# Two weight slots of each gate and up chunk get their low halves from an accumulating transfer

**Trace summary.** The page is one execution under the profiler, slowest core; times in us unless marked ns, Lnnn a source line. Parts: engine busy times, 40 slices in busy tenths (PEclk is TensorE's granted clock), DMA queues, the critical chain, the costliest instruction groups (busy, mean ns, idle before and its releaser), DMA issues.

```text
span 2591.4 us, 34224 instructions
## 1 busy us (share of the span) xinstructions
PE 2562.1 (99%) x13659; PEld 2103.4 (81%) x13659; DVE 1954.8 (75%) x2311; ACT 1339.8 (52%) x1568; POOL 189.2 (7%) x346
## 2 busy tenths in 40 slices
PE   8999999999999999999999999999999999999998
PEld 7888888888888777878788888888888888888887
DVE  6888888887767796959666766555668888888876
ACT  5555555555556366446455544433455455555554
POOL 2000000000000011010001112000100000000000
PEclk9999999999999999999999999999999999999999
DMA  6767676667776575656488779643767677766655
GB/s 213 232 210 242 210 236 218 217 208 228 216 210 195 184 228 159 179 165 181 146 280 257 252 245 281 201 155 130 239 190 230 222 226 225 227 219 218 210 201 175
DMA packets 278576, 548.21 MB, mean 212 GB/s; under 512 B 25020, under 2 KB 35424, under 8 KB 278032
## 3 DMA queue, kind: packets, MB, share of 16 engines
q1 hardware_dynamic: 253904, 478.60, 58.3%
q0 software_dynamic: 24192, 66.89, 8.8%
q10 hardware_dynamic: 320, 0.53, 0.1%
HBM read 508.15 MB, written 37.77 MB: 211 GB/s over the span
## 4 chain that ended last, share of the span: by engine, by line
PE 86%; DVE 8%; ACT 3%; DMA 2%; issue 1%; POOL 0%; SPq 0%; DVEq 0%; ACTq 0%; POOLq 0%
PE pp L794 14%; PE pp L795 14%; PE pp L796 14%; PE pp L415 11%; PE pp L416 11%; PE pp L417 11%; DVE wlo L376 2%; PE pa L794 1%; PE pb L796 1%; PE pb L795 1%; PE pb L794 1%; PE pa L795 1%; PE pa L796 1%; ACT whi L371 1%; DMA raw<-in_ffn_w_up 1%
## 5 line engine op out<-in xcount | busy, mean ns | idle before, releaser
L376 DVE TENSOR_TENSOR wlo<-raw,whi 128x1024 fp32r<-128x1024 f32 (+1 forms) x764 | 919.6, 1216 | 345.9 <-ACT whi L371 326.2
L371 ACT ACTIVATE whi<-raw 128x1024 fp32r<-128x1024 f32 (+1 forms) x764 | 798.0, 1053 | 626.5 <-PE pp L417 438.1
L794 PE MATMUL pp<-whi,xhi 128*128 128x512 f32 x1040 | 404.6, 389 | 0.0
L795 PE MATMUL pp<-whi,xlo 128*128 128x512 f32 x1040 | 404.6, 389 | 0.0
L796 PE MATMUL pp<-wlo,xhi 128*128 128x512 f32 x1040 | 404.6, 389 | 0.0
L415 PE MATMUL pp<-whi,xhi 128*128 128x512 f32 (+1 forms) x928 | 370.6, 399 | 0.7 <-DVE xlo L533 0.7
L417 PE MATMUL pp<-wlo,xhi 128*128 128x512 f32 (+1 forms) x928 | 359.6, 388 | 0.1
L416 PE MATMUL pp<-whi,xlo 128*128 128x512 f32 (+1 forms) x928 | 359.6, 387 | 0.0
L847 ACT ACTIVATE whi<-tw 128x1024 fp32r<-128x1024 f32 x124 | 131.6, 1062 | 276.3 <-PE pp L796 131.6
L794 PEld LDWEIGHTS pp<-whi,xhi 128*128 128x128 f32 x1040 | 195.2, 188 | 40.7
L796 PEld LDWEIGHTS pp<-wlo,xhi 128*128 128x128 f32 x1040 | 195.2, 188 | 40.6
(11 more groups left out here) (528 smaller groups left out, 3669.7 us busy)
## 6 DMA issues: line engine op xcount, KB each, us to landing
raw<-in_ffn_w_gate SPq DMA_DIRECT2D x176, 512.0 KB, 4.3
raw<-in_ffn_w_up SPq DMA_DIRECT2D x176, 512.0 KB, 4.7
raw<-in_ffn_w_down SPq DMA_DIRECT2D x176, 512.0 KB, 4.6
raw<-in_w_in SPq DMA_DIRECT2D x144, 512.0 KB, 4.3
hid_dram<-hid_t POOLq DMA_DIRECT2D x43, 512.0 KB, 5.0
xq<-hid_dram POOLq DMA_DIRECT2D x156, 128.0 KB, 3.8
raw<-in_w_lift SPq DMA_DIRECT2D x32, 512.0 KB, 5.9
raw<-in_w_out SPq DMA_DIRECT2D x32, 512.0 KB, 5.1
```

The source lines that it names most:

```text
L371: nc.scalar.activation(whi[:, s, :, 0:width], raw[:, r % RING, :, 0:width], ACT.Copy).then_inc(whi_ready, 1)
L376: nc.vector.tensor_tensor(wlo[:, s, :, 0:width], raw[:, r % RING, :, 0:width], whi[:, s, :, 0:width].bitcast(F32), ALU.subtract).then_inc( ...
L794: nc.tensor.matmul(out, a_hi, whi[:, s, block, :], start=start, stop=False)
L795: nc.tensor.matmul(out, a_lo, whi[:, s, block, :], start=False, stop=False)
```

**Old kernel.**

| what | value |
|---|---|
| time, median of 3 runs | 2595.72 us (2595.5 to 2599.13) |
| span of the profiled execution | 2591.4 us |
| TensorE busy (PE) | 2562.1 us, 99% |
| VectorE busy (DVE) | 1954.8 us, 75% |
| ScalarE busy (ACT) | 1339.8 us, 52% |
| GpSimd busy (POOL) | 189.2 us, 7% |
| mean granted TensorE clock | 0.999 |

**Computes.**

```python
def _swiglu_ffn(x, norm_g, w_gate, w_up, w_down):
    h = _rmsnorm(x, norm_g)
    return (jax.nn.silu(h @ w_gate) * (h @ w_up)) @ w_down
h = h + 0.5 * _swiglu_ffn(h, ffn1_norm[l], ffn1_w_gate[l], ffn1_w_up[l], ffn1_w_down[l])
# ... the mixing branches and the attention to memory ...
h = h + 0.5 * _swiglu_ffn(h, ffn2_norm[l], ffn2_w_gate[l], ffn2_w_up[l], ffn2_w_down[l])
```

**Modification.** In chunks 1 to 10 of both blocks, for the plain slots t = 7 and t = 11, ScalarE first writes minus the rounded weights into `wlo`, then makes `whi` as before. GpSimd then issues a transfer that adds `raw` onto `wlo`. VectorE skips these 40 subtractions. Whoever waits for such a low half (TensorE, and the load that uses the `raw` buffer next) waits for the transfer's end. `ident_ready` and `consts_ready` become one semaphore, with its counts changed to match.

```diff
+LO_ADDED = (7, 11)
...
+        def wait_lo(eng, n):
+
+            if n in ADDED:
+                eng.wait_ge(sem("lo_added"), 16 * (ADDED[n] + 1))
+            else:
+                eng.wait_ge(wlo_ready, n + 1 - sum(a < n for a in ADDED))
+
         def raw_free(sp, r):
             if r >= RING:
-                sp.wait_ge(wlo_ready, freed_by[r - RING] + 1)
+                wait_lo(sp, freed_by[r - RING])
...
+        def less_hi(act, w):
+
+            s, n, r = slot_of(w, 0)
+            act.wait_ge(*loaded(r))
+            act.wait_ge(slot_used, n - RING + 1)
+            nc.scalar.activation(wlo[:, s, :, :], raw[:, r % RING, :, :], ACT.Copy, scale=-1.0)
+
+        def add_raw(pool, w):
+
+            s, n, r = slot_of(w, 0)
+            pool.wait_ge(whi_ready, n + 1)
+            nc.gpsimd.dma_start(wlo[:, s, :, :].bitcast(F32), raw[:, r % RING, :, :], accum_op=ALU.add).then_inc(sem("lo_added"), 16)
...
             for i in range(NFC):
                 hidden_out(pool, tag, i)
+                if i + 1 in SEVEN:
+                    for t in LO_ADDED:
+                        add_raw(pool, prods[tag + "gu"][2 * i + 2]["pair"]["plain"][t][2])
...
-            pe.wait_ge(wlo_ready, n + 1)
+            wait_lo(pe, n)
...
                 for t, (_, _, w, _) in enumerate(pair["plain"]):
+                    if w in ADDED:
+                        less_hi(act, w)
                     split_hi(act, w, 0)
...
-                    split_lo(dve, w, 0)
+                    if w not in ADDED:
+                        split_lo(dve, w, 0)
```

More of the change, by code:

```diff
@@ L253, in count_marks, with added_slots @@
     return [{name: n + 1 for n, name in enumerate(marks)} for marks in (sums, acts, banks)]
+def added_slots(prods):
+    return [prods[tag + "gu"][2 * i]["pair"]["plain"][t][2] for tag in ("f1", "f2") for i in SEVEN for t in LO_ADDED]
 def build(nc, A):
     prods, turns, nats, moved, raw_of, freed_by = plan()
+    ADDED = {n: k for k, n in enumerate(added_slots(prods))}
     SUMS, ACTS, BANKS = count_marks()
@@ L333, in build @@
         PRM_LOADED = [sem(f"prm_loaded{g}") for g in range(2)]
-        rstd_ready, ident_ready = sem("rstd_ready"), sem("ident_ready")
+        rstd_ready = sem("rstd_ready")
         consts_ready, prm_turned, prm_ready = sem("consts_ready"), sem("prm_turned"), sem("prm_ready")
@@ L825, in form @@
                 return [a[:, u, f, :] for a in sums]
-            pe.wait_ge(wlo_ready, w + 1)
+            wait_lo(pe, w)
             product(M1, x(0, A_FIRST), w % RING, 0, first, final)
             product(e11, x(1, A_FIRST), w % RING, 1, False, last).then_inc(slot_used, 1)
-            pe.wait_ge(wlo_ready, w + 2)
+            wait_lo(pe, w + 1)
             product(M5, form(S_DIFF), (w + 1) % RING, 0, first, final)
             product(M7, form(S_CROSS), (w + 1) % RING, 1, first, final).then_inc(slot_used, 1)
-            pe.wait_ge(wlo_ready, w + 3)
+            wait_lo(pe, w + 2)
             if first:
@@ L836, in unit_pe @@
             product(e12, form(S_FOUR), (w + 2) % RING, 0, first, False).then_inc(slot_used, 1)
-            pe.wait_ge(wlo_ready, w + 4)
+            wait_lo(pe, w + 3)
             product(M6, form(S_THREE), (w + 3) % RING, 0, first, final)
@@ L1003, in ffn_act @@
                     if t == after[-1] + 1:
-                        act.wait_ge(wlo_ready, last_unit(pair) + UW)
+                        wait_lo(act, last_unit(pair) + UW - 1)
                         copy_first(act, pair, tw[:, 0, :])
@@ L1448, in aux_pe @@
         def aux_pe(pe):
-            pe.wait_ge(consts_ready, 1)
+            pe.wait_ge(consts_ready, 2)
             multiply_normed(pe, AUX, AUX["free"], "mixnorm", [ready_of(prods["f1dn"][3])], 2, width=AUXW)
@@ L1479, in aux_dve @@
             v_ = nc.vector
-            dve.wait_ge(consts_ready, 1)
+            dve.wait_ge(consts_ready, 2)
             link(dve, v_.tensor_scalar(omu, prm[:, PRM["mu_rkv"]:PRM["mu_rkv"] + 24], -1.0, 1.0, ALU.mult, ALU.add))
@@ L2652, in _ @@
             g.affine_select(out=ident[:, :], in_=ident[:, :], compare_op=ALU.not_equal, fill=1.0, base=0,
-                            pattern=[[-1, P]], channel_multiplier=1).then_inc(ident_ready, 1)
-            pool.wait_ge(ident_ready, 1)
+                            pattern=[[-1, P]], channel_multiplier=1).then_inc(consts_ready, 1)
+            pool.wait_ge(consts_ready, 1)
             link(pool, g.memset(nat[:, :, 0:P], 0.0))
@@ L2946, in _ @@
         def _(pe):
-            pe.wait_ge(ident_ready, 1)
+            pe.wait_ge(consts_ready, 1)
             gain_turn(pe)
```

**Effect.** The edit cost 4.8% of the run time.

The changed kernel takes 2720.25 us (median of 3 runs, 2716.5 to 2723.17), 124.5 us more than before. The ratio is 1.0478, interval [1.0455, 1.0501]. That is 6.2 us for each of the 20 chunks that it touches.

The account below looks back on a forecast made before the run. The prediction took TensorE to bound the chunks; waits of about 4, 2.5 and perhaps 1 us make 7.5 us for each of 20 chunks, 150 us on top of 2595, so 2745 us, range 2660 to 2870.

Parts of the forecast that it names:

- TensorE bounds the chunks, so VectorE's relief gives nothing: In the chunks, TensorE is busy 269.26 of 270 us; VectorE waits for others, so removing its 40 subtractions gives nothing.
- About 4 us of waiting ahead of t = 7: Ahead of slot t = 7, behind unit two: TensorE waits about 4 us in each chunk for the low half.
- 8.8 us of path: For t = 7: two ScalarE copies, 2.1 us, about 0.2 for handing over, and a transfer of 6.5; 8.8 in sum.
- 4.7 of room: For t = 7: ScalarE splits the slot at 126.17, TensorE wants it at 130.8, which leaves 4.7 us.
- the landing: The accumulating transfer, estimated at 6.5 us since it also reads its destination; GpSimd's own transfer of this size takes 5.0.
- Another 2.5 us ahead of t = 11: Ahead of slot t = 11: its load waits for the held raw buffer, so TensorE waits 2.5 us more per chunk.
- 148.4 and 145.7: At t = 11: the low half is there at 148.4, while TensorE, itself 4 us late, wants it at 145.7.
- the path of t = 11: For t = 11: 8.8 us from the load's landing, near 139.6, until the low half is there.
- the forecast's own chain: For t = 11: raw buffer held until about 135, load lands 4.7 us later, near 139.6, then 8.8 us to the low half.
- Perhaps 1 us at the next chunk's first unit: At the next chunk's first unit: the late raw buffer of t = 11 delays it by perhaps 1 us.

**Why the prediction was right in its course and wrong in two of its terms.**

**The main cause.** The change puts a transfer into a path that has no room for it. With t = 7 alone made by the transfer the kernel took 80.2 us more (2678.46), of which TensorE stood still for 57.8 us ahead of that slot. With no transfer, but the raw buffer of t = 11 kept until TensorE was done with t = 10, it took 43.4 us more (2638.25). The two together are 123.6 us, and the change cost 124.5. That they add up so closely is partly chance. In the changed kernel the waits for the units' low halves are 18.6 us, where the kept buffer alone made 34.2, and the slower clock takes about 30 us, where it took about 18 with t = 7 alone. Nothing was there to pay for it: with the 40 subtractions taken away and nothing in their place the kernel took 0.9992 of the time before, interval [0.9981, 1.0002].

**TensorE bounds the chunks, so VectorE's relief gives nothing: right.** TensorE was busy for 269.26 of 270 us before, and the run without the subtractions stayed within 0.2% of it.

**About 4 us of waiting ahead of t = 7, from 8.8 us of path against 4.7 of room: right in kind, too large in size.** Copies, issue and landing took 7.3 us in the chunk read (131.85 to 139.14), and TensorE was short by 2.9 (136.27 to 139.14). The term that was mis-sized is the landing: the forecast took 6.5 us, to allow for a second reading, of the destination, and the 40 transfers landed in 4.8 at the median. Whether such a reading lengthens the landing, no run shows. The transfers do take more engine time: the software queue's share went from 8.8% of 2591.4 us to 12.4% of 2714.7, which is 2.7 us of all sixteen engines for each transfer, against 1.65 for a weight load of the same size (58.3% of 2591.4 us for 478.60 MB). But the bytes counted on that queue rose by 20.97 MB, 0.52 for each of the 40, so no second reading is in that count, and a weight load differs in more than this: it comes from HBM by another queue. The Trainium skill, on the page "Collectives: The Full Stack", section "The bandwidth ceiling: the fold count and why AG ≠ RS ≠ AR", says that the add of a reducing collective needs two source reads and so pushes twice the read traffic; the trace agrees in direction, with 1.6 times the engine time. On the page "DMA: Bandwidth & Descriptors", section "Anatomy of one DMA — SWDGE (gpsimd) path", the Trainium skill gives 2.0 us and one microsecond per 436 KB, by which 512 KB would be an estimate of 3.2 us; here no transfer of the 40 took less than 4.5, and the measurement decides.

**Another 2.5 us ahead of t = 11: wrong.** TensorE's waits for transfers in the changed kernel, 58.0 us in all, are those that t = 7 causes alone (57.8) and a single one of 0.5 us ahead of t = 11. (The forecast's own two times, 148.4 and 145.7, are 2.7 apart.) The term that was mis-sized is the path of t = 11, put at 8.8 us. In the chunk read its copies began at 143.86, its transfer was issued at 146.17 and landed 4.5 later: 6.8 us, for which 7.9 were left before t = 11 began at 151.79. How late t = 7 lands cancels out here: the load for t = 11 starts from that landing, but TensorE does too. By the forecast's own chain (4.7 for the load, then the path, against 10.9 us of TensorE's work from t = 7 to t = 11) 6.8 in place of 8.8 leaves about 0.6 us of wait. The slower clock removed that in the chunk read, since it kept TensorE in t = 7 for 1.7 us more. In three chunks it did not come; in one of them, with TensorE going on at 287.73, the copies for t = 11 waited for the load until 292.51 and TensorE then stood still for 0.50 us, and in the other two no wait is seen. With t = 11 alone from the transfer the wait does appear, 28.1 us in 20 chunks; there its copies wait for the silu on ScalarE and TensorE isn't late.

**Perhaps 1 us at the next chunk's first unit: right.** TensorE's waits for the units' low halves are 18.6 us in 20 chunks, 0.9 in each, against 1.2 us in all before. The run that only kept the raw buffer longer shows the chain: the unit's first sum on VectorE waited 104.6 us in all for `raw`, where it had waited 47.0 before, and the kernel lost 43.4. With the change that wait was 97.6.

**The clock was missing from the sum.** Behind 17 of the 20 waits of some 2.9 us TensorE ran part of t = 7 at 1.2 GHz; in the chunk read, 12 matmuls came in four microseconds, where there were 19 ahead of the wait. Over the two blocks that is about 30 us, with a granted clock of 0.97 and 0.96, in a stretch of 400 us of each, where it had been 1.00. The Trainium skill, on the page "TensorE: Matmul & The Clock Gate", section "What's actually happening", says that a gate sets this clock by how busy the array has lately been; the trace agrees there, with 1.00 ahead of the wait and 0.57 behind it.

So 2745 us was forecast and 2720.25 came. Per chunk the forecast was 4 and 2.5 and 1, 7.5 us. Measured were waits of 2.9, nothing and 0.9, about 1.5 for the slower clock and about 0.7 of busy time that is not assigned, 6.0 of 6.2 us. The waits alone are half of the forecast; that the sum came near is partly luck, as terms that were too large and a clock that was left out pull in opposite directions.

**What to carry to other kernels.**

Here the bounding engine ran without gaps, and relieving another one was worth nothing (0.9992), though that one was busy for 335.70 of 401 us; leaving the work out altogether is one cheap run that shows it. Before work is moved to a slower path, compare that path with the time from the buffer's becoming free to its being wanted, at the very place in the order: here 7.3 us stood against 4.4 behind a unit, and the same transfer for another slot of the chunk (t = 10) cost 42.4 us and not 80.2. Count also how much longer the input buffer is kept, for a late reload alone cost 43.4 us.

**What the runs showed of the hardware that was not expected.**

A transfer that is issued sooner need not land sooner. For t = 7, issue behind one copy in place of two left the loss at 82.1 us, against 80.2, because the landing went from 5.0 to 5.8 us at the median. In one chunk, weight loads filled 80.2% of the engines' time in the first 3.1 us after that issue, against 44.8% in the same stretch after the later one, and the transfer had 16.6% against 46.1%. For t = 10 the landing took 6.4 us. Over all runs the same 512 KB landed in 4.5 to 7.9 us, a spread of 3.4 us.

TensorE's clock can fall behind a short wait: behind one of 2.71 us it ran at 1.2 GHz, and the half-clock stretch then cost 1.7 us in that chunk (4.44 in place of 2.72 for 12 matmuls), more than half of the wait itself. The length of the wait alone did not decide it: behind one of 2.69 us, in another chunk of the same execution, the clock stayed at 1.00, and the same 58 us of waits came with about 30 us lost to the clock in the changed kernel and about 18 with t = 7 alone.
